# First half of each expert's gate weights gathered as float32, with 16 of 64 weight copies left out

## What was changed

The host passes the gate weights as two arrays of 2048 columns. The first, `w_eg_a` (chunks 0 to 3), is never copied; each block gathers it straight from float32, cast on the way, into columns 0 to 2047 of `Wgu`. The second, `w_eg_b`, is copied to bfloat16 as before, in 16 DMAs of two experts each, and gathered with the up weights from a `wgu` of 6144 columns. So there are 48 copies in place of 64 (21 in the convolution stage instead of 24, 3 instead of 4 at the Fourier stage, 10 instead of 20 in the scan, 9 instead of 10 in the output stage, 5 instead of 6 in routing), and each block has two `Wgu` gathers in place of one.

```diff
-    w_eg_d = din("w_eg", [32, 128, KC, 512])
+    w_eg_a = din("w_eg_a", [32 * 128, 2048])
+    w_eg_b = din("w_eg_b", [32 * 128, 2048])
...
-    wgu = dtmp("wgu", [32 * 128, 8192], BF16)
+    wgu = dtmp("wgu", [32 * 128, 6144], BF16)
...
-        for src, dst in ((w_eg_d, wgu[:, 0:4096]), (w_eu_d, wgu[:, 4096:8192])):
-            for ex in range(32):
-                cast_list.append((dst[ex * 128:(ex + 1) * 128, :], src.rearrange("e p k f -> e p (k f)")[ex]))
-        C_FOUR, C_PH0, C_PH1, N_PH1 = 24, 28, 28, 20
+        for ex in range(16):
+            cast_list.append((wgu[ex * 256:(ex + 1) * 256, 0:2048], w_eg_b[ex * 256:(ex + 1) * 256, :]))
+        for ex in range(32):
+            cast_list.append((wgu[ex * 128:(ex + 1) * 128, 2048:6144], w_eu_d.rearrange("e p k f -> e p (k f)")[ex]))
+        C_FOUR, C_PH0, C_PH1, N_PH1 = 21, 24, 24, 10
         C_OUT = C_PH1 + N_PH1
-        C_ROUTE = 58
+        C_ROUTE = 43
...
+        def gather_gu(pool, t):
+            b = blk_of(t)
+            for lo, hi, src in ((0, 2048, w_eg_a), (2048, 8192, wgu)):
+                pool.indirect_dma_start(out=Wgu[t % NSTR][:, lo:hi], out_offset=None, in_=src[:, :],
+                                        in_offset=bass.IndirectOffsetOnAxis(ap=widx[:, b:b + 1], axis=0),
+                                        bounds_check=last_w, oob_is_err=False).then_inc(d_wgu[t % NSTR], 16)
...
                 if t + NSTR < NB:
                     pool.wait_ge(s_xu, t + 1)
-                    gather_w(pool, t + NSTR, Wgu, wgu, d_wgu)
+                    gather_gu(pool, t + NSTR)
...
             def gate_up(t):
-                pe.wait_ge(d_wgu[t % NSTR], 16 * (t // NSTR + 1))
+                pe.wait_ge(d_wgu[t % NSTR], 32 * (t // NSTR + 1))
```

More of the change, by code:

```diff
@@ L630, in build @@
         cast_list = []
-        for src, dst in ((w_eg_d, wgu[:, 0:4096]), (w_eu_d, wgu[:, 4096:8192])):
-            for ex in range(32):
-                cast_list.append((dst[ex * 128:(ex + 1) * 128, :], src.rearrange("e p k f -> e p (k f)")[ex]))
-        C_FOUR, C_PH0, C_PH1, N_PH1 = 24, 28, 28, 20
+        for ex in range(16):
[3 more added lines that the diff above has]
+        C_FOUR, C_PH0, C_PH1, N_PH1 = 21, 24, 24, 10
         C_OUT = C_PH1 + N_PH1
-        C_ROUTE = 58
+        C_ROUTE = 43
         def cast_weights(pool, first, last):
-            for n in range(first, min(last, 64)):
+            for n in range(first, min(last, 48)):
                 if n >= 4:
@@ L1882, in route_pool @@
         def route_pool(pool):
-            cast_weights(pool, C_ROUTE, 64)
+            cast_weights(pool, C_ROUTE, 48)
             pool.reg_mov(last_w, 32 * 128 - 1)
@@ L1890, in route_pool @@
             for i in range(4):
-                pool.wait_ge(d_cast[i], 16 * 16)
+                pool.wait_ge(d_cast[i], 16 * 12)
             pool.wait_ge(s_rt, 109)
             for t in range(NSTR):
-                gather_w(pool, t, Wgu, wgu, d_wgu)
+                gather_gu(pool, t)
         def first_pool(pool):
@@ L1922, in expert_pool @@
             for s in range(NSTR):
-                pool.wait_ge(d_wgu[s], 16 * NPS)
+                pool.wait_ge(d_wgu[s], 32 * NPS)
                 pool.wait_ge(d_wd[s], 16 * NPS)
@@ L2227, in _prep_inputs @@
     m["wr"] = np.ascontiguousarray(wr.reshape(KC, 128, 36).transpose(1, 0, 2))
-    m["w_eg"] = np.ascontiguousarray(g("w_eg")[0].reshape(32, KC, 128, 512).transpose(0, 2, 1, 3))
+    weg = g("w_eg")[0].reshape(32, KC, 128, 512).transpose(0, 2, 1, 3).reshape(32 * 128, KC * 512)
+    m["w_eg_a"] = np.ascontiguousarray(weg[:, 0:2048])
+    m["w_eg_b"] = np.ascontiguousarray(weg[:, 2048:4096])
     m["w_eu"] = np.ascontiguousarray(g("w_eu")[0].reshape(32, KC, 128, 512).transpose(0, 2, 1, 3))
```

## The computation

```python
def expert_block(args):
    xb, e = args                       # 128 rows, one expert
    return (jax.nn.silu(xb @ w_eg[e]) * (xb @ w_eu[e])) @ w_ed[e]

y_rows = lax.map(expert_block, (rows, blk_exp)).reshape(n_rows, d)
# w_eg, w_eu: [32, 1024, 512] float32; w_ed: [32, 512, 1024] float32
```

## Baseline

| | us |
|---|---|
| time, median of 3 runs | 2790.4 |
| lowest and highest of them | 2783.56, 2917.74 |
| the profiled execution's own time | 2813.47 |
| its span (core 3, the slowest) | 2811.9 |
| shortest core span (core 0) | 2658.1 |
| PE busy | 1981.3 (70%) |
| DVE busy | 1433.4 (51%) |
| ACT busy | 1128.1 (40%) |
| POOL busy | 1106.3 (39%) |

### One profiled run, no edit

How to read it: one execution, slowest core, us unless ns; L and a number is a source line. 1 busy time by engine, 2 the same in 40 slices (tenths; PEclk the granted TensorE clock), 3 DMA queues, 4 the chain that set the end, 5 groups by cost and what they waited for, 6 DMA issues and landing times.

```text
span 2811.9 us, 38366 instructions; the slowest of 8 cores (2658.1 to 2811.9 us)
## 1 busy us (share of the span) xinstructions
PE 1981.3 (70%) x11654; PEld 1038.3 (37%) x11654; DVE 1433.4 (51%) x1603; ACT 1128.1 (40%) x1860; POOL 1106.3 (39%) x790
## 2 busy tenths in 40 slices
PE   6987787758956667674999992255878788889000
PEld 1454344323434334342566661122433333345000
DVE  1548898872156577782555555511322222233467
ACT  2725566421227666672766661011221122223122
POOL 1610001000346677783566651232654445555000
PEclk9989898879979899997999997677998899999555
DMA  9969978959847689878878868699998956675898
GB/s 293 304 162 180 132 127 147 164 111 206 260 120 228 162 202 178 194 173 242 232 233 253 216 198 122 178 227 221 244 246 225 238 133 156 160 245 140 258 367 353
DMA packets 220578, 578.60 MB, mean 206 GB/s; under 512 B 38744, under 2 KB 117080, under 8 KB 198624
## 3 DMA queue, kind: packets, MB, share of 16 engines
q0 software_dynamic: 68800, 242.40, 44.0%
q1 hardware_dynamic: 151584, 333.76, 37.6%
HBM read 801.26 MB, written 226.76 MB: 366 GB/s over the span
## 4 chain that ended last, share of the span: by engine, by line
PE 44%; DMA 26%; DVE 10%; issue 7%; ACT 4%; another core or an unknown queue 3%; SPq 3%; POOL 2%; DVEq 0%; ACTq 0%; POOLq 0%
PE ps_bank L1948 9%; DMA sb_Wgu<-wgu,sb_widx 8%; DMA out<-sb_of 5%; DMA tok_s<-sb_tokb 5%; PE ps_bank L699 4%; PE ps_bank L1564 4%; PE ps_bank L1537 4%; PE ps_bank L1967 3%; DVE sb_mt L1410 2%; PE ps_bank L915 2%; PE ps_bank L917 2%; PE ps_bank L1573 2%; PE ps_bank L1559 2%; DMA sb_hbr<-hb_s 2%
## 5 line engine op out<-in xcount | busy, mean ns | idle before, releaser
L1948 PE MATMUL ps_bank<-sb_Wgu,sb_hTx 128*128 128x512 bf16 x1536 | 387.9, 411 | 89.3 <-DMA sb_Wgu<-wgu,sb_widx 84.6
L803 DVE SCALAR_TENSOR_TENSOR sb_acc<-sb_pre,sb_cpar,sb_acc 128x4356 f32<-128x4356 bf16 x64 | 304.3, 4755 | 6.7
L699 PE MATMUL ps_bank<-sb_uT,sb_wcb 128*128 128x512 bf16 (+1 forms) x1152 | 268.6, 391 | 6.7 <-ACT sb_pre L748 5.2
L1948 PEld LDWEIGHTS ps_bank<-sb_Wgu,sb_hTx 128*128 128x128 bf16 x1536 | 154.8, 104 | 285.4 <-issue 150.2
L2022 DVE TENSOR_TENSOR sb_actb<-ps_bank,sb_sgb 128x512 bf16<-128x512 f32 x96 | 66.4, 691 | 368.0 <-PE ps_bank L1948 329.8
L1967 PE MATMUL ps_bank<-sb_Wd,sb_actT 128*128 128x512 bf16 x768 | 187.9, 389 | 23.7 <-DMA sb_Wd<-w_ed,sb_widx 18.3
L2013 DVE TENSOR_TENSOR sb_yblk<-ps_bank,sb_g 128x512 f32<-128x512 f32 x192 | 123.6, 685 | 159.0 <-PE ps_bank L1967 85.3
L1410 DVE TENSOR_TENSOR sb_mt<-ps_bank,sb_eb 128x1024 bf16<-128x1024 f32 x128 | 156.1, 1219 | 64.2 <-ACT sb_eb L1343 58.4
L1866 POOL DMA_INDIRECT sb_Wgu<-wgu,sb_widx x96 | 98.8, 1029 | 204.3 <-PE ps_bank L1948 133.9
L1986 ACT COPY sb_hTx<-ps_bank 128x512 bf16<-128x512 bf16 x96 | 56.3, 586 | 290.1 <-PE ps_bank L1937 218.1
L699 PEld LDWEIGHTS ps_bank<-sb_uT,sb_wcb 128*128 128x128 bf16 x1152 | 116.1, 103 | 130.5 <-issue 40.8
(11 more groups left out here) (279 smaller groups left out, 4145.8 us busy)
## 6 DMA issues: line engine op xcount, KB each, us to landing
sb_xt<-x SPq DMA_DIRECT2D x64, 512.0 KB, 9.4
wgu<-w_eg POOLq DMA_DIRECT2D x32, 1024.0 KB, 34.3
wgu<-w_eu POOLq DMA_DIRECT2D x32, 1024.0 KB, 13.5
sb_wmh<-w_mod SPq DMA_DIRECT2D x16, 1024.0 KB, 14.7
sb_tabs<-dft_tab SPq DMA_DIRECT2D x4, 4096.0 KB, 24.1
sb_xq<-tok_s SPq DMA_DIRECT2D x16, 1024.0 KB, 8.8
y_s<-sb_yout SPq DMA_DIRECT2D x32, 512.0 KB, 7.3
sb_yt<-y_s SPq DMA_DIRECT2D x32, 512.0 KB, 10.0
```

Source lines behind the costliest of these rows:

```text
L699: mm = pe.matmul(psA[g % 4][:, 0:n], lhsT=wb[:, kc, j * 128:(j + 1) * 128], rhs=uT[:, kc, tok0:tok0 + n], start=(kc == 0), stop=(kc == KC ...
L803: dve.scalar_tensor_tensor(out=ab[:, :], in0=pb[:, tap:tap + CL], scalar=cpar[:, cc, tap:tap + 1], in1=ab[:, :], op0=ALU.mult, op1=ALU.add ...
L1948: mm = pe.matmul(dst[:, :], lhsT=hTb[t % 2][:, kc, :], rhs=Wgu[t % NSTR][:, off + kc * 512:off + (kc + 1) * 512], start=(kc == 0), stop=(k ...
```

## Forecast, written ahead of the run

The prediction took the expert stage's first 483 us to be bound by DMA; +45 us added, mostly float32 bytes there, and -25 us for sixteen copies removed gave net +20 us, 2810 us, range 2762 to 2855 us.

## On the chip

Run time went up by 1.7%.

| | before | after |
|---|---|---|
| fastest and slowest of the runs compared, us | 2783.56, 2790.4 | 2828.6, 2838.47 |
| ratio, with its 95% interval | | 1.0172 (1.0117 to 1.0226) |
| profiled execution's own time, us | 2813.47 | 2816.99 |
| span of the slowest core, us | 2811.9 (core 3) | 2815.4 (core 1) |
| first gather of Wgu, mean of 8 cores, us from the start | 1744 | 1720 |

The change makes the kernel 48 us slower (2834.8 over 2787.0 us, the means of the runs compared): slower, by less than 2%. In the profiles the stages ahead of the experts end 24 us earlier, and the expert stage is 54 us longer. Means of times in this document leave out runs in which one die was over 1% longer than the other at a lower clock, and runs over 1.5% longer than the fastest of the same kernel; the two profiled executions above are among those, so their spans are not compared.

The account below looks back on a forecast made before the run.

Parts of the forecast that it names:

- dearer casts: Expert stage: a cast gather at twice the inferred cost, nothing given back early, would make 2880 us; slower overall given 0.21.
- the price of the 96 added gathers: Expert stage, GpSimd: 96 more gathers of 1.02 us each, of which 3 us would show, GpSimd being busy 205 of 483 us.
- The float32 bytes: Expert stage's first 483 us: 0.5 MB more per Wgu load, 1.5 to 2.3 us each, 35 to 53 us over 23 loads.
- the rival in the prediction: Expert stage: casting gathers cost by bytes written, so it stays unchanged and copies' 25 to 40 us come off: 2755 us; faster given 0.14.
- The copies left out: Before the expert stage: sixteen copies fewer take 15 us off the scan and 10 us off the convolution, -25 us.

## Afterwards

### Why the prediction was near on the bytes and the copies, and wrong about the second gather

It forecast slower, 2810 us or +20, and the kernel became slower by 48 us, ratio 1.0172 (1.0117 to 1.0226). That 2834.8 us still lies in its range, 2762 to 2855 us, is luck: the upper part of the range stood for dearer casts, and the time came from elsewhere. Run again with the experiments' kernels, the same change cost 77 us (2745.2 to 2822.1).

The main cause is the second gather in each block, not the float32 data. With all 64 copies kept and everything in bfloat16, splitting the one gather of Wgu in two took the kernel from 2745.2 to 2805.3 us, 60 us. An extra gather per block that moves no weights at all took it to 2809.2 us.

- **The step that failed** is the price of the 96 added gathers. The prediction took them at 1.02 us of GpSimd each and, since GpSimd was busy only 205 of 483 us, let 3 us of it show. As a price of GpSimd's time that was about right: on another chip, a memset of the same length in place of the gather made GpSimd as busy, 6.37 us a block, and one run took 2753.5 us where before took 2775.3 us there, with the expert stage 4 us longer on the cores without late signals. But a gather is also a DMA of the queue, with completions, and that part was given no price. The added gathers cost some 60 us.
- **Where those 60 us are.** Most of them fall on the cores of one die. In each profile of a kernel with a second gather, ScalarE, VectorE and GpSimd wait on that die for signals of TensorE that come late (late signals below), in the case read closely 3 us after the work. The work itself was done: three signals came 0.09 us apart, while on cores without late signals the last two are never closer than the 1.73 us of the eight matmuls between them. With one gather a block, 21 to 50% of TensorE's signals on cores 4 to 7 are late, by 1.9 to 2.4 us on the mean; with two bfloat16 gathers 40 to 51%, by 2.7 to 2.9 us; with the memset 24 to 51%, by 1.9 to 2.5 us. In the two profiles of the change such waits are 17.7 to 29.1% and 16.3 to 30.7% of that die's chain in the expert stage. On the other die the extra gather costs far less: with the empty one the spans of its cores grew by 15 us on the mean, against 76 us on the disturbed die. The time is that of the slowest core, so the disturbed die decides. The single-gather kernel had such waits in both its profiles too, less evenly. That they were in the trace of before, 6.8% of the chain on its slowest core, was there to be read.
- **The float32 bytes: mechanism right, size at the low end where it applies.** The prediction put 35 to 53 us on 23 weight loads that wait for DMA; the trace of before has 25 loads in that stretch on the slowest core, and 35 in the whole stage. On cores bound by their gathers, float32 for half the gate lengthened the stage by 34 us, and for the other half by 46 us more. But on the slowest core, which waits for signals and not for data, part of it may hide: float32 took the kernel from 2805.3 to 2814.3 us with 64 copies and from 2784.0 to 2822.1 with 48. The runs are too few to fix the term between 9 and 38 us. The 34 and 46 us on the other cores speak against the rival in the prediction, that a casting gather costs only by the bytes it writes, for these did not change.
- **The copies left out: right up to the expert stage.** -25 us was forecast for 16 copies fewer. The first gather of Wgu came 24 us earlier in the change (1744 to 1720 us) and 25 us earlier with two bfloat16 gathers (1747 to 1722), though two profiles of one kernel differ by some 15 us there. At the kernel's end it showed as 21 us with bfloat16 gathers (2805.3 to 2784.0) and not at all with float32 (2814.3 to 2822.1); with two or three runs of most of these kernels, that doesn't fix it.
- **What stays open** is why signals are held back. It is shown that adding gathers makes a whole die suffer, even without weights and with 3,072 packets in all. That GpSimd's time for them isn't it rests on the memset kernel alone, on another chip and with no kernel with two gathers beside it. Whether the added completions, the fetching of descriptors or something else holds TensorE's signals back, no run here separates, nor how much of the 60 us is their delay. The Trainium skill, "DMA: Bandwidth & Descriptors", section "Latency and other measured facts", offers contention for the port of the descriptor rings, as a best guess, for two slower DMA engines; nothing here tests whether that bears on signals.

### What to carry to other kernels

Count the DMAs that GpSimd issues, not only their bytes and their issue time: in a loop of 8 us a block with four indirect DMAs, a fifth cost 2%, even when it moved no weights. A split that saves copies upstream has to be paid from that, so look first for a form that keeps one gather a block. Price an added operation by all that it occupies, and where the chain of a baseline already holds waits that the profile can't place, expect a change to the same stage to move them.

### What the runs showed that I had not expected

- A gather whose 128 indices are all out of bounds still takes GpSimd 1.04 us and puts 32 packets in the queue.
- Late signals keep to the expert stage, where GpSimd's gathers run, and in the kernels with two gathers almost wholly to one die (at most 8.8% of the chain on a core of the other): the same die in all seven profiles taken on one chip, and the other die in the profile of the change in the first comparison, whose chip isn't known. TensorE's granted clock shows little of it: with the empty gather 0.89 on a core with 33.0% late signals and 0.93 on one with none.
- The form of the copies seems to matter: with the same bytes in 64 copies, but written to two tensors of 4096 columns instead of one of 2048 and one of 6144, and half of them in other shapes, the first gather came 37 us later (1786 against 1749 us). That is one profile of each.
